# Leaving out the filler products on TensorE while a mixture-of-experts layer routes its tokens

## The chip, the cores and the metric

The kernel runs on one core of a Trainium2 chip. The metric is the time of one execution on the device, in microseconds (us). A core has a matrix engine (TensorE, PE in the profile, with its weight loads as PEld), three engines for elementwise work (VectorE or DVE, ScalarE or ACT, GpSimd or POOL), a queue that mainly issues transfers (SyncE or SP) and 16 DMA engines. TensorE's clock is granted at one of two levels, 1.2 or 2.4 GHz; the profile gives the granted clock of any stretch as a share of the higher one, so 0.50 is the lower level.

## The reference, cut to what matters

Two layers run on 512 tokens of width 1024, in float32. Each layer has a token mixer and then a mixture of experts, which is the part that matters here:

```python
def hierarchical_moe(h, w_group, b_group, w_expert, b_expert, w1, w3, w2):
    t = h.reshape(-1, d)
    g_prob = jax.nn.softmax((t @ w_group + b_group), axis=-1)
    g_val, g_idx = lax.top_k(g_prob, 1)                     # one of 4 groups
    e_logits = (t @ w_expert + b_expert).reshape(-1, 4, 4)
    in_group = jnp.take_along_axis(e_logits, g_idx[:, :, None], axis=1)[:, 0]
    e_val, e_idx = lax.top_k(in_group, 2)                   # two of its 4 experts
    ...
    hid = jax.nn.silu(jnp.einsum('td,edf->tef', t, w1)) * jnp.einsum('td,edf->tef', t, w3)
    out = jnp.einsum('tef,efd->td', hid * combine[..., None], w2)
```

Only the two chosen experts of a token have a weight other than zero in `combine`, so the kernel computes only these.

## The kernel before

The program is written out by hand, one stream of instructions for each engine, with semaphores between them; nothing reorders it. Each layer's mixture of experts (`moe(l)`, l = 0 and 1) goes through these steps, and each is a wait for the one before it.

1. **Router.** TensorE multiplies the normed tokens with the router's weights and adds up the partial products (L817), which gives the logits.
2. **Ranks.** VectorE finds the chosen experts in some fifteen small steps. TensorE then adds up, with four small products (L1065 to L1069), which place each token takes within its expert's rows.
3. **Row indices.** VectorE works out the slots from the ranks and writes eight one-hot matrices `R`; TensorE multiplies each with a matrix `Bm` of 23 columns (L1075, recorded under the helper's line L738) and so gets, for each of 23 blocks of 128 rows, the tokens that belong there. VectorE turns them into integers (L2070) and signals `d_idx`.
4. **Gather.** GpSimd waits for `d_idx` and issues one indirect DMA for each block (L696), which fetches the token rows from HBM into `xg`. It issues the first two at once, the others as buffers come free.
5. **Blocks.** For each block b TensorE transposes the gathered rows (`turn_rows`, L1087, two halves of four), VectorE and ScalarE scale one half each into `xgT` (L2094, L1543), and TensorE multiplies with the experts' first two matrices (`up`, 32 products of 512 columns, under L738), later with the third (`down`). A block of the first kind holds two experts, in two halves of 64 rows. SyncE reloads a weight slot once `up` or `down` of the block that used it is done (semaphores `pe_h` and `pe_o`). GpSimd at last gathers the results, and VectorE adds them to the residual.

Between these steps stand nine filler products in each layer, which have no part in the result: the function `busy(n)` multiplies the identity with a matrix of ones into PSUM bank 7, where the next real product starts afresh. Two stand behind the router (ahead of the wait for the choices, `d_m`), one behind the ranks (ahead of the wait for `R`, `d_r`), and six behind the row indices, ahead of

```python
                busy(6)
                pe.wait_ge(sem(f"d_idx.{l}"), count(f"d_idx.{l}", 1))
                turn_rows(0)
                up(0)
                turn_rows(1)
```

Each is recorded as two matrix instructions and two weight loads, all under L1049.

The part of TensorE's program that the change touches:

Of the kernel before, what the change touches and what calls it, by code (L numbers as in the profile page):

```python
# [24 lines left out]
P = 128  # L25
# [83 lines left out]
def build(nc, t):  # L109
    with ExitStack() as ctx:  # L110
        def sb(name, shape, dt=F32):
            return ctx.enter_context(nc.sbuf_tensor(name, shape, dt))
# [3 lines left out]
        def sem(name):  # L116

            if name.split(".")[0] not in BY_LAYER:
                name = name.split(".")[0]
            name = SECOND_LIFE.get(name, (name, 0))[0]  # L120
            if name not in sems:
                sems[name] = ctx.enter_context(nc.semaphore(name.replace(".", "_l")))
            return sems[name]

        def count(name, value):

            base, _, use = name.partition(".")
            if use and base in BY_LAYER:
                value = value + SECOND_LIFE.get(name, (name, 0))[1]
            elif use:  # L130
                value = value + (int(use) - (base == "x_up")) * PER_USE[base]
            return value + (base in CREDIT)
# [55 lines left out]
        bank = [ctx.enter_context(nc.psum_tensor(f"bank{i}", [P, 512], F32)) for i in range(8)]  # L188
# [8 lines left out]
        ident = sb("ident", [P, P])  # L197
# [3 lines left out]
        ones = sb("ones", [P, P])  # L201
# [172 lines left out]
        def rep(ap, n):  # L374

            return ap.unsqueeze(1).broadcast_to([ap.shape[0], n, ap.shape[1]])
# [358 lines left out]
        def _(pe):  # L735
# [307 lines left out]
            tile_out(1, 1)  # L1043
            gate(1, (2, 3))

            def busy(n, b=7):

                for _ in range(n):
                    pe.matmul(bank[b][:].rearrange("p (a q) -> p a q", q=P), ident[:], rep(ones[:], 4), start=True, stop=True)  # L1049

            def moe(l):
                i = 1 + 2 * l
                pe.wait_ge(sem(f"rt_in.{l}"), count(f"rt_in.{l}", 80))
# [2 lines left out]
                if l == 0:  # L1056
# [2 lines left out]
                narrow_tokens(router_bank(l), rtw, slice(3 * P, SEQ), normed_columns(i)).then_inc(sem("pe_parts"), 1)  # L1059
                narrow_sum(2 + 2 * l, bank[4], rt_parts, slice(0, NG + NE)).then_inc(sem(f"pe_rt.{l}"), 1)  # L1060

                busy(2)
                pe.wait_ge(sem(f"d_m.{l}"), count(f"d_m.{l}", 1))
                ranks = bank[5][:, 0:2 * NT * NE]
                pe.matmul(ranks, ones[:], row_base.rearrange("p c e t -> p (c e t)"), start=True, stop=False)  # L1065
# [3 lines left out]
                pe.matmul(bank[5][:, 2 * NT * NE:2 * NT * NE + NE], ones[:], incl[:, :, NT - 1], start=True, stop=True  # L1069
                          ).then_inc(sem(f"pe_rank.{l}"), 1)  # L1070

                busy(1)
                for n in range(2 * NT):
                    pe.wait_ge(sem(f"d_r.{l}"), count(f"d_r.{l}", n + 1))
                    last = mm(bank[6][:, 0:NB], R[:, n, :], Bm[:, n, :], n, 2 * NT)  # L1075
# [48 lines left out]
                def down(n):  # L1124
# [8 lines left out]
                                          w2s[s][:, k, hh * 512:(hh + 1) * 512], k, 2)  # L1133
                    last.then_inc(sem(f"pe_o.{l}"), 1)

                busy(6)
                pe.wait_ge(sem(f"d_idx.{l}"), count(f"d_idx.{l}", 1))
                turn_rows(0)
                up(0)
# [17 lines left out]
                for first_ob in range(SURE, OVER, 5):  # L1157
                    with filled(pe, filling, first_ob):
                        for ob in range(first_ob, first_ob + 5):
                            with filled(pe, filling, ob):  # L1160
# [7 lines left out]
                                down(NP + ob)  # L1168

            moe(0)  # L1170


# [45 lines left out]
            for tt in range(NT):  # L1218
# [5 lines left out]
                for i in range(3):  # L1224
                    for k in range(KD):
                        n = 512 if i < 2 or tt < 2 else KVH * HD
# [94 lines left out]
            for tt in range(NT):  # L1321
                turn_tile(3, tt)
                if tt == 2:
                    gate(3, (2, 3))
            moe(1)


# [1005 lines left out]
```

## Time and profile before

| | us |
|---|---|
| median of 3 runs (1312.93 to 1314.85) | 1314.01 |
| the profiled execution | 1310.76 |
| its span, first to last instruction | 1308.9 |
| mean granted TensorE clock over the span | 0.970 |

The profiled execution's time holds its span and 1.9 us around it. It is one execution, and 3.25 us below the median of the others. In all views the times count from the span's first instruction. In a line of the timeline the first number is the start, the second the time from the first to the last end of a run of like instructions (`x8` is eight of them), then engine, line, operation and tiles; in square brackets stands how long the engine was idle before, and for whom. Matrix instructions overlap: their ends are modelled.

### The profile page before, as it was taken

What the parts mean: (1) busy time and instruction counts of PE and PEld (TensorE: products, weight loads), DVE (VectorE), ACT (ScalarE), POOL (GpSimd) and SP (SyncE); (2) the same over time, 40 slices, a digit from 0 to 9 for tenths busy, and PEclk for the clock granted to TensorE, in tenths of its full rate; (3) what the DMA queues carried; (4) which work ended last, traced back from release to release, by engine and by line L of the source; (5) the groups of instructions that cost most, each with busy time, mean ns of one, the idle gap of its engine ahead of it and who ended that gap; (6) DMA issues with size and microseconds to landing.
All of it is one profiled execution on the core that took longest, in us unless ns stands there. A gap on an engine that the chain in (4) does not pass through costs nothing.

```text
span 1308.9 us, 15046 instructions
## 1 busy us (share of the span) xinstructions
PE 1189.5 (91%) x4903; PEld 638.3 (49%) x4903; DVE 645.2 (49%) x1372; ACT 376.2 (29%) x954; POOL 186.1 (14%) x281
## 2 busy tenths in 40 slices
PE   5999999999999999978999939999889897899990
PEld 3566665656666554444344424433554444344440
DVE  2367668667676643463233251068755425322223
ACT  2144444444443320021122122112264532121110
POOL 1012232323232330001000030011200000100002
PEclk9999999999999999998999969999989999999996
DMA  9941992643724625785999866000380015799976
GB/s 327 326 128 49 350 304 72 241 157 108 248 97 167 258 80 205 297 330 190 412 421 421 354 211 233 1 0 1 83 303 1 1 72 218 281 416 420 420 309 227
DMA packets 102714, 285.94 MB, mean 218 GB/s; under 512 B 18224, under 2 KB 51296, under 8 KB 86384
## 3 DMA queue, kind: packets, MB, share of 16 engines
q1 hardware_dynamic: 82816, 245.65, 49.9%
q10 hardware_dynamic: 13776, 22.57, 5.2%
q0 software_dynamic: 6048, 16.79, 3.6%
q8 instruction: 39, 0.64, 0.2%
q14 instruction: 35, 0.29, 0.1%
HBM read 270.24 MB, written 27.85 MB: 228 GB/s over the span
## 4 chain that ended last, share of the span: by engine, by line
PE 74%; DVE 8%; DMA 6%; ACT 3%; DVEq 3%; issue 2%; SPq 2%; POOL 1%; ACTq 1%; POOLq 0%
PE bank L738 60%; DMA wts<-in_moe_w 2%; PE bank L909 2%; PE bank L1200 2%; DVE work L1707 1%; DMA work<-in_ada_w 1%; ACT xn L1658 1%; PE bank L1087 1%; DMA work<-slot_rows,work 1%; DVE wts L1707 1%; PE bank L1251 1%; PE bank L1049 1%; DVE xn L2255 1%; SPq L453 1%; PE bank L1264 1%
## 5 line engine op out<-in xcount | busy, mean ns | idle before, releaser
L738 PE MATMUL bank<-wts 128*128 128x512 f32 (+1 forms) x1312 | 458.8, 501 | 0.5 <-DVE work L1707 0.5
L738 PE MATMUL bank<-wts,work 128*128 128x512 f32 (+1 forms) x1088 | 376.1, 595 | 14.8 <-DVEq L2096 6.8
L738 PEld LDWEIGHTS bank<-wts 128*128 128x128 f32 x1312 | 243.7, 190 | 178.5 <-issue 163.4
L738 PEld LDWEIGHTS bank<-wts,work 128*128 128x128 f32 (+1 forms) x1088 | 148.8, 166 | 216.1 <-issue 200.6
L1707 DVE SCALAR_TENSOR_TENSOR work<-work,bank 128x256 f32<-128x256 f32 x58 | 24.3, 419 | 183.8 <-ACT work L1552 162.8
L1334 ACT ACTIVATE work<-bank 128x512 f32<-128x512 f32 (+2 forms) x120 | 62.8, 538 | 167.0 <-PE bank L738 125.4
L738 PE MATMUL bank<-work 128*64 128x512 f32 (+2 forms) x336 | 104.8, 576 | 6.6 <-DVE work L2065 4.9
L1707 DVE SCALAR_TENSOR_TENSOR work<-work 128x512 f32<-128x512 f32 (+4 forms) x121 | 93.8, 776 | 27.9 <-ACT work L1621 20.5
L1707 DVE SCALAR_TENSOR_TENSOR wts<-wts,cond 128x1024 f32<-128x1024 f32 x68 | 87.8, 1292 | 4.1
L1552 ACT ACTIVATE work<-bank 128x256 f32<-128x256 f32 x26 | 10.0, 384 | 226.7 <-PE bank L738 226.7
L696 POOL DMA_INDIRECT work<-xn_rows,work x26 | 26.1, 1005 | 261.6 <-PE bank L1087 217.0
L738 PEld LDWEIGHTS bank<-work 128*64 128x64 f32 (+1 forms) x336 | 37.5, 159 | 36.9 <-issue 26.3
L660 POOL TENSOR_TENSOR work<-work 128x256 f32<-128x256 f32 x32 | 27.8, 868 | 170.2 <-DVE work L1929 126.6
L2113 DVE TENSOR_TENSOR work<-bank,work 128x512 f32<-128x512 f32 x26 | 18.0, 691 | 61.5 <-PE bank L738 61.5
L1543 ACT ACTIVATE work<-bank,modcol,acol 128x128 f32<-128x128 f32 x104 | 39.2, 457 | 26.0 <-PE bank L1087 26.0
L1658 ACT ACTIVATE xn<-xn,work 128x128 f32<-128x128 f32 (+3 forms) x64 | 35.1, 549 | 36.2 <-DVE work L2259 36.2
L1340 ACT ACTIVATE xn<-x_res 128x1024 f32<-128x1024 f32 x16 | 16.8, 1052 | 97.1 <-DVE x_res L1978 66.9
L622 POOL TENSOR_TENSOR rstd<-ssq,expo 128x1 f32<-128x1 f32 x16 | 9.2, 577 | 247.4 <-ACT ssq L1344 247.4
L2255 DVE CUSTOM_DVE_ANT_0 xn<-bank,work 128x128 f32<-128x128 f32 (+3 forms) x64 | 27.6, 487 | 33.8 <-PE bank L1251 33.8
L738 PE MATMUL bank<-xn,work 128*64 128x512 f32 x96 | 42.2, 592 | 0.0
L1464 ACT ACTIVATE work<-work 128x128 f32<-128x128 f32 x128 | 40.5, 387 | 0.9 <-DMA work<-running_sums 0.8
L1486 ACT ACTIVATE work<-work 128x256 f32<-128x256 f32 x32 | 13.4, 417 | 90.0 <-POOL work L662 90.0
(233 smaller groups left out, 1291.5 us busy)
## 6 DMA issues: line engine op xcount, KB each, us to landing
wts<-in_moe_w SPq DMA_DIRECT2D x90, 1024.0 KB, 23.1
wts<-in_ada_w SPq DMA_DIRECT2D x10, 4096.0 KB, 13.3
work<-in_moe_w SPq DMA_DIRECT2D x24, 1024.0 KB, 24.5
wts<-in_ssd_w_in SPq DMA_DIRECT2D x15, 1024.0 KB, 11.3
slot_rows<-work ACTq DMA_DIRECT2D x26, 512.0 KB, 7.8
xn<-in_moe_w SPq DMA_DIRECT2D x12, 1024.0 KB, 16.1
wts<-in_ssd_w_in SPq DMA_DIRECT2D x16, 512.0 KB, 12.4
work<-running_sums ACTq DMA_DIRECT2D x32, 256.0 KB, 3.6
```

The source lines that it names most:

```text
L660: pool.tensor_tensor(yb, yb, skip, ALU.add)
L696: pool.indirect_dma_start(xg[b % 2], None, xn_dram[l], bass.IndirectOffsetOnAxis(ap=idx[:, BLOCK_AT[b]:BLOCK_AT[b] + 1], axis=0), bounds_c ...
L738: return pe.matmul(out, lhsT, rhs, start=(k == 0), stop=(k == n - 1))
L909: last = pe.matmul(bank[6][:, h * HD:(h + 1) * HD], wmat[:, h, :], xdt[:, h * HD:(h + 1) * HD], start=True, stop=True)
L1200: pe.matmul(bank[6 + n % 2][:, 0:w], qiT[rows, h // 2, tt * P:(tt + 1) * P], kiT[rows, 0:w], start=True, stop=True).then_inc(sem("pe_is"), 1)
L1334: return act.activation(out, in_, ACT.Copy)
L1464: act.activation(sums[j % 2][:, h, :], sums[j % 2][:, h, :], ACT.Relu, bias=gacs[par][:, j, h:h + 1], scale=-1.0)
L1543: act.activation(xgT[par][:, 4 + k, :], bank[1][:, k * P:(k + 1) * P], ACT.Identity, bias=modcol[:, 3 * i, 4 + k:5 + k], scale=acol[:, i, ...
L1658: act.activation(Sm[u % 2][:, i, 0:w], Sm[u % 2][:, i, 0:w], ACT.Exp, bias=nmx[:, kv, i:i + 1], accum_out=rsum[:, tt % 2, 4 * kv + i:4 * k ...
L1707: return dve.scalar_tensor_tensor(out=out, in0=a, scalar=s, in1=b, op0=op0, op1=op1)
L2113: dve.tensor_tensor(yo[par][:, 0:512], bank[6][:], gatebc[:, 0:512], ALU.mult)
L2255: dve.tensor_tensor_reduce(out=Sm[u % 2][:, i, 0:w], in0=bank[i][:, 0:w], in1=sel[:, tt, 0:w], scale=HD ** -0.5, scalar=-3e38, op0=ALU.add ...
```

## The change

The function `busy` and its three calls in each layer's `moe` are removed from TensorE's program, that is nine products a layer and eighteen in all. Nothing else is edited; no wait, no semaphore and no transfer changes.

```diff
-            def busy(n, b=7):
-
-                for _ in range(n):
-                    pe.matmul(bank[b][:].rearrange("p (a q) -> p a q", q=P), ident[:], rep(ones[:], 4), start=True, stop=True)
-
             def moe(l):
...
                 narrow_sum(2 + 2 * l, bank[4], rt_parts, slice(0, NG + NE)).then_inc(sem(f"pe_rt.{l}"), 1)
 
-                busy(2)
                 pe.wait_ge(sem(f"d_m.{l}"), count(f"d_m.{l}", 1))
...
                           ).then_inc(sem(f"pe_rank.{l}"), 1)
 
-                busy(1)
                 for n in range(2 * NT):
...
-                busy(6)
                 pe.wait_ge(sem(f"d_idx.{l}"), count(f"d_idx.{l}", 1))
                 turn_rows(0)
                 up(0)
```

## Rows read from the trace of the kernel before

**Rows 1.** The page, chain that ended last: its shares by engine.

```profile
PE 74%; DVE 8%; DMA 6%; ACT 3%; DVEq 3%; issue 2%; SPq 2%; POOL 1%; ACTq 1%; POOLq 0%
```

**Rows 2.** Instructions of one line, L1049: nanoseconds min/median/max, first and last start.

```profile
L1049 PE MATMUL bank<-ones,ident x36: 592/592/1201, 579.1 to 1119.6; 128*128 128x512 f32 x36
```

**Rows 3.** The chain in order of time, both layers: start, us, what.

```profile
593.83 7.34 PE bank L1049 x12
...
1112.98 7.18 PE bank L1049 x12
```

**Rows 4.** Timeline of layer 0's routing and first block.

```profile
579.12 1.96 PE L1049 MATMUL bank<-ones,ident 128*128 128x512 f32 x4
...
584.63 0.79 PE L1065 MATMUL bank<-work,ones 128*128 128x128 f32 x2 [3.55 <-DVE work L2036]
...
586.07 0.45 PE L1069 MATMUL bank<-work,ones 128*128 128x16 f32 x2
...
590.22 3.61 PE L738 MATMUL bank<-work 128*128 128x23 f32 x16 [1.81 <-DVE work L2065]
...
593.66 7.52 PE L1049 MATMUL bank<-ones,ident 128*128 128x512 f32 x12
...
595.06 1.27 POOL L696 DMA_INDIRECT work<-xn_rows,work  x1 [23.23 <-DVEq L2071]
...
601.01 1.05 PE L1087 MATMUL bank<-ident,work 128*128 128x128 f32 x8
...
602.16 1.50 ACT L1543 ACTIVATE work<-bank,modcol,acol 128x128 f32<-128x128 f32 x4 [7.00 <-PE bank L1087]
...
603.79 7.09 PE L738 MATMUL bank<-wts,work 128*64 128x512 f32 x32 [1.73 <-DVEq L2096]
```

**Rows 5.** Timeline of the same steps in layer 1.

```profile
1099.86 1.96 PE L1049 MATMUL bank<-ones,ident 128*128 128x512 f32 x4
...
1104.47 0.49 PE L1065 MATMUL bank<-work,ones 128*128 128x128 f32 x2 [2.65 <-DVE work L2036]
...
1105.24 0.29 PE L1069 MATMUL bank<-work,ones 128*128 128x16 f32 x2
...
1109.59 3.38 PE L738 MATMUL bank<-work 128*128 128x23 f32 x16 [3.10 <-DVE work L2065]
...
1112.80 7.36 PE L1049 MATMUL bank<-ones,ident 128*128 128x512 f32 x12
...
1114.10 1.11 POOL L696 DMA_INDIRECT work<-xn_rows,work  x1 [20.71 <-DVEq L2071]
...
1120.00 1.05 PE L1087 MATMUL bank<-ident,work 128*128 128x128 f32 x8
```

**Rows 6.** Windows (PEclk, the granted clock, is third from the end), layer 0.

```profile
584.00:584.50 0.50, 0.00 (x0) 0.00 (x0) 0.42 (x2) 0.00 (x0) 0.00 (x0) 0.79 1.08 459
...
597.50:598.00 0.50, 0.50 (x1) 0.05 (x1) 0.50 (x2) 0.00 (x0) 0.13 (x1) 0.56 0.66 221
```

**Rows 7.** Windows, layer 1.

```profile
1109.50:1110.00 0.50, 0.41 (x3) 0.41 (x4) 0.50 (x4) 0.00 (x0) 0.00 (x0) 0.94 0.00 0
```

```profile
1116.50:1117.00 0.50, 0.50 (x3) 0.20 (x2) 0.50 (x2) 0.00 (x0) 0.01 (x1) 0.74 0.01 0
```

**Rows 8.** First gather of layer 0, then of layer 1: issue to landing.

```profile
DMA to landing us min/median/max: 4.6/4.6/4.6
```

```profile
DMA to landing us min/median/max: 2.8/2.8/2.8
```

**Rows 9.** Timeline, TensorE alone: the transposes between the layers.

```profile
780.50 1.97 PE L781 MATMUL bank<-ident,xn 128*128 128x128 f32 x8 [1.25 <-DVE xn L1743]
785.21 1.97 PE L781 MATMUL bank<-ident,xn 128*128 128x128 f32 x8 [2.73 <-DVE xn L1743]
787.60 1.78 PE L781 MATMUL bank<-ident,xn 128*128 128x128 f32 x8 [0.42 <-DVE xn L1743]
```

**Rows 10.** Windows there.

```profile
789.00:789.50 0.50, 0.38 (x3) 0.14 (x1) 0.08 (x1) 0.40 (x3) 0.00 (x0) 0.92 1.03 389
```

**Rows 11.** Windows around the end of `up(0)` (last two: DMA share, GB/s).

```profile
608.00:612.00 4.00, 3.97 (x22) 1.83 (x18) 0.59 (x2) 0.38 (x1) 0.00 (x0) 1.00 0.00 0
```

```profile
1126.00:1130.00 4.00, 4.00 (x19) 1.42 (x16) 0.00 (x0) 0.10 (x1) 0.00 (x0) 1.00 0.31 123
...
1140.00:1150.00 10.00, 10.00 (x52) 3.91 (x52) 3.41 (x8) 2.02 (x6) 0.99 (x1) 1.00 1.01 402
```

## The prediction, made before the changed kernel ran

> **What bounds the kernel now.** I read the page first. The chain that ended last lies on TensorE for 74% [rows 1], so what holds up TensorE is likely to hold up the end. The question is whether the fillers do. The list of one line's instructions gives 36 filler records of 592 ns median, the longest 1201 ns [rows 2]: 18 products of two records, some at half clock. The chain in order of time then answers for twelve of the 18: the six products ahead of the first gathered block lie on it in both layers, for 7.34 and 7.18 us [rows 3]. That is what the change seems to offer, 14.5 us, and most of it isn't there, for two reasons that the timeline and the windows show.
>
> The first is the gather. TensorE can't transpose block 0 before its rows are in. GpSimd issues the gather of layer 0 at 595.06 [rows 4] and it lands 4.6 us later [rows 8], at 599.66; the transposes start at 601.01. So the fillers hold back only the last 601.01 - 599.66 = 1.35 us. In layer 1 it is 1114.10 + 2.8 = 1116.90 against 1120.00 [rows 5, 8]: 3.10 us. Together 4.45 us.
>
> The second is the clock. In the window 584.0 to 584.5 it averages 0.79 [rows 6]: at 1.00 for 0.29 us and at 0.50 from then on, so it fell to 1.2 GHz at 584.29, 3.2 us after the last of the first two fillers had ended (579.12 + 1.96 = 581.08) [rows 4]. The row indices' products, from 590.22 on, did not bring it back. It rose at 597.94 (0.56 in 597.5 to 598.0 leaves 0.06 us at 1.00) [rows 6], 4.28 us after the six fillers had begun at 593.66 [rows 4]. In layer 1 it fell at 1109.94 and rose at 1116.76 [rows 7], 3.96 us after the fillers began at 1112.80 [rows 5]. So block 0 finds 2.4 GHz only because the fillers have run.
>
> **The change part by part.** I take each part in both layers, as a shift of the end of `up(0)`.
>
> The two fillers behind the router and the one behind the ranks stand beside VectorE's choice of experts: TensorE is idle again before the ranks, for 3.55 us in layer 0 [rows 4] and from 1101.82 to 1104.47, 2.65 us, in layer 1 [rows 5]. Their own time costs and saves nothing. What they do is hold the clock. In layer 0 they didn't: the four rank products ran at half clock, 584.63 to 586.52, 1.89 us. In layer 1 they did: 1104.47 to 1105.53, 1.06 us. Without them the pause in layer 1 runs from about 1099.9 to 1104.47, 4.6 us, longer than the 3.2 us after which the clock fell in layer 0, so I charge layer 1 the difference, 0.83 us, and for the row indices, which then run at half clock from their start, 3.61 - 3.38 = 0.23 us [rows 4, 5]. Sum +1.06 us, in layer 1 alone. From below it is 0, if the clock holds over 4.6 us; from above another 1.06 us in layer 0, since in executions where layer 0's clock now holds as layer 1's does, layer 0 loses it too. VectorE's steps wait for these products, and the index signal, the gather and all behind it move along.
>
> The six fillers go. TensorE waits for the gather instead, and block 0 is transposed 1.35 us earlier in layer 0 and 3.10 us earlier in layer 1 (before the 1.06 above). These are the gains. They meet three prices.
>
> The eight transposes take 1.05 us at full clock [rows 4, 5]. At half clock, eight of the same shape took 1.97 us [rows 9]. ScalarE, which scales the second half, starts 0.10 us behind their end, and `up(0)` starts 0.13 us after ScalarE is done (602.16 + 1.50 = 603.66 against 603.79) [rows 4], so the whole difference counts: +0.92 us a layer.
>
> `up(0)` takes 7.09 us at full clock [rows 4], in 32 products of 512 columns. At half clock they go half as fast, so a stretch of X us at half clock costs X/2. No row shows `up` at half clock, so X must be bounded. From below: 1.4 us, the time between the start of the last run of transposes at 787.60 and the rise at about 789.04 (0.92 in 789.0 to 789.5 is 0.42 us at 1.00) [rows 9, 10], if the transposes of block 0 count for as much. From above: the whole stretch from the row indices to the rise, 597.94 - 590.22 = 7.72 and 1116.76 - 1109.59 = 7.17 us, 7.45 in the mean, if those products counted toward the rise. The nearest rows are the fillers themselves, products of 512 columns without a break: 4.28 and 3.96 us. `up(0)` stands behind a pause, from the end of the transposes to its own start (602.06 to 603.79, 1.7 us), where the fillers had work right ahead; so I take half a microsecond more, X = 4.6 us, and +2.3 us a layer.
>
> The sum: layer 0 -1.35 + 0.92 + 2.3 = +1.87 us; layer 1 -3.10 + 1.06 + 0.92 + 2.3 = +1.18 us; together +3.05 us.
>
> Does all of it reach the end? The end of `up(0)` lets SyncE reload the first weight slots. In layer 0 the DMA engines moved nothing from 608 to 612, in layer 1 their share was down to 0.31 from 1126 to 1130, and once `up(0)` was done they were busy throughout (1.01 from 1140 to 1150) [rows 11]. So the weights can't run ahead while `up(0)` is late: TensorE's blocks and the transfers shift together, one for one. The gather for block 1 is issued with the first and has until the end of `up(0)`. In layer 1 SyncE's loads for expert 4 wait for the first gather and come 1.06 us later; the share of 0.31 ahead of `up(0)`'s end hides that.
>
> At one place a rule of the Trainium skill bears on this. The transposes at 785 to 789 are all that TensorE did before the clock rose at 789.04 [rows 9, 10]. The page "TensorE: Matmul & The Clock Gate", section "Part 4: PE-mode transpose", says the opposite, that transposes don't count as activity for the clock. The trace disagrees with that here. By the rule the transposes of block 0 would give `up(0)` no start, which speaks for the second rival below and a sum of +5.9 us; by the row they may shorten X, which speaks for the third.
>
> Added to the profiled execution's own time: 1310.76 + 3.05 = 1313.8 us. That execution lies 3.25 us under the median, and the shift belongs on the median as well: 1314.01 + 3.05 = 1317.1 us, 0.23% above. What a measurement of this kernel can tell from no change is about 0.2%, or 2.6 us, so this is just past it.
>
> **The rivals.**
> - *Late rise.* X is 7.45 us: only long unbroken work brings the clock back, and what comes before `up(0)` gives nothing. Then 3.73 us a layer in place of 2.3: +5.9 us, 1319.9 us. For it: the row indices were 3.6 us of unbroken work and no rise came with them. Against: the fillers' 512 columns needed some 4 us, counted alone.
> - *Early rise.* The transposes bring the rise near and X is 1.4 us, 0.7 a layer: -0.16 us with the 1.06, -1.2 without; with X = 3 us +1.4. About 1314.3 us, no change. For it: rows 9 and 10. Against: three runs of eight transposes stood there, from 780.5 on, block 0 has one, and a pause follows it.
> - *The gain is kept.* The other side: TensorE keeps or regains 2.4 GHz by the time of block 0's transposes, without fillers. Then the 4.45 us are saved, 1309.6 us. It decides where the half clock costs less than 1.35 us in layer 0 and 3.10 us in layer 1, that is where the clock stands at 1.00 when block 0 is transposed. Against: in both layers it stood at 0.50 before the six fillers began.
> - *It doesn't reach the end.* Transfers that lag anyway take the delay up: 1314.0 us. Against it rows 11; for it only that the DMA engines are saturated behind `up(0)`.
>
> **How the numbers follow.** The forecast, a rise some 4 to 6 us into `up(0)`, has 0.57; its own range is +2.0 to +4.6 us (by the terms above the sum is X - 1.55, so +2.05 to +4.05 for X between 3.6 and 5.6, and up to half of layer 0's possible 1.06 us on top), 1316.0 to 1318.6. The late rise has 0.12, the early one 0.20, the gain kept 0.06, the delay hidden 0.05. Slower by over 0.2% is the late rise and all of the forecast's range but some 0.09 at its foot: 0.60. Faster is the gain kept: 0.06. The rest, 0.34, is within 0.2%. The range for 8 in 10 leaves out the gain kept, the lower edge of the early rise and about half of the late one: 1312.4 to 1319.8 us.
>
> **What would show it right or wrong.** In the profile after, no line for the fillers; TensorE idle ahead of the first transposes, released by the gather's transfer; PEclk 0.50 from before the ranks to some 4.6 us into `up(0)`; transposes of about 1.97 us; `up(0)` of about 9.4 us in place of 7.09. The distance from the logits' end to the end of `up(0)` should grow by about 1.9 us in layer 0 and 1.2 in layer 1, and everything behind keep its length. I am wrong if PEclk is 1.00 when block 0 is transposed, if `up(0)` takes under 8 us or over 10.5, or if the stretch behind `up(0)` shrinks by what `up(0)` lost.

## The result, and the profile after

The changed kernel takes 1320.36 us (median of 5 runs, 1317.74 to 1322.86) against 1314.01 us. The ratio is 1.0043, with an interval of 1.0029 to 1.0058: 5.65 us slower, between 3.8 and 7.6. The profiled execution took 1318.35 us with a span of 1316.6 us and a mean granted clock of 0.955, where that of before had 0.970. The forecast of slower, by the half clock in block 0, held; its size, 3.05 us, was too small, and the median lies 0.6 us above the upper end of the range (before's median times the ratio, 1319.7 us, just inside).

The chain of the changed kernel by engine shows next to nothing: "issue", time in which an engine waited for nothing that the profile shows, has 3% in place of 2% [rows 1].

```profile
PE 74%; DVE 8%; DMA 6%; ACT 3%; DVEq 3%; issue 3%; SPq 2%; POOL 1%; ACTq 0%; POOLq 0%
```

The timeline shows it. All line numbers behind the removed code are lower by 5 to 8: L1059 was L1065, L1063 was L1069, L1080 was L1087. Layer 0 first, which answers to [rows 4]:

```profile
587.23 0.80 PE L1059 MATMUL bank<-work,ones 128*128 128x128 f32 x2 [4.57 <-DVE work L2028]
...
592.83 3.61 PE L738 MATMUL bank<-work 128*128 128x23 f32 x16 [3.71 <-DVE work L2057]
...
602.47 1.94 PE L1080 MATMUL bank<-ident,work 128*128 128x128 f32 x8 [6.03 <-DMA work<-xn_rows,work]
606.13 9.72 PE L738 MATMUL bank<-wts,work 128*64 128x512 f32 x32 [1.72 <-issue]
```

Then layer 1, as in [rows 5]:

```profile
1111.21 0.80 PE L1059 MATMUL bank<-work,ones 128*128 128x128 f32 x2 [4.47 <-DVE work L2028]
...
1112.65 0.45 PE L1063 MATMUL bank<-work,ones 128*128 128x16 f32 x2
1117.15 3.61 PE L738 MATMUL bank<-work 128*128 128x23 f32 x16 [4.05 <-DVE work L2057]
1125.25 1.94 PE L1080 MATMUL bank<-ident,work 128*128 128x128 f32 x8 [4.50 <-DMA work<-xn_rows,work]
1128.92 9.45 PE L738 MATMUL bank<-wts,work 128*64 128x512 f32 x32 [1.72 <-issue]
```

Where the six fillers stood, TensorE now waits for the gather's transfer, 6.03 and 4.50 us after the row indices. Then the transposes take 1.94 us in place of 1.05 and `up(0)` 9.72 and 9.45 us in place of 7.09. Layer 1's ranks take 1112.65 + 0.45 - 1111.21 = 1.89 us in place of 1.06. The chain in order of time has the gather where it had the fillers [rows 3]:

```profile
597.68 4.66 DMA work<-xn_rows,work
602.33 0.14 issue
602.47 1.10 PE bank L1080 x4
...
606.13 9.73 PE bank L738 x32
```

The windows (PEclk third from the end, then DMA share and GB/s) give the reason, for layer 0 and layer 1:

```profile
592.00:602.00 10.00, 3.61 (x16) 3.49 (x16) 7.69 (x25) 0.42 (x2) 2.26 (x2) 0.50 0.48 167
602.00:606.00 4.00, 1.94 (x8) 1.57 (x8) 1.37 (x4) 1.49 (x4) 0.82 (x1) 0.50 0.23 86
606.00:611.00 5.00, 4.87 (x12) 1.65 (x14) 0.00 (x0) 0.01 (x1) 0.16 (x1) 0.50 0.18 50
611.00:612.00 1.00, 1.00 (x6) 0.41 (x4) 0.00 (x0) 0.00 (x0) 0.00 (x0) 0.76 0.00 0
612.00:616.00 4.00, 4.00 (x20) 1.31 (x17) 0.00 (x0) 0.11 (x1) 0.00 (x0) 1.00 0.00 0
```

```profile
1133.00:1134.00 1.00, 1.00 (x6) 0.37 (x4) 0.00 (x0) 0.00 (x0) 0.00 (x0) 0.65 0.97 393
1134.00:1138.50 4.50, 4.50 (x23) 1.50 (x20) 0.00 (x0) 0.10 (x1) 0.00 (x0) 1.00 0.33 134
```

The clock is 0.50 from the row indices on and rises inside `up(0)`: at 611.48 in layer 0 (0.76 of the microsecond from 611 is 0.52 us at 1.00), 5.35 us after its start, and at 1133.70 in layer 1, 4.8 us after it. Up to `up(0)`'s end the DMA engines run dry as before (0.00, 0.33) [rows 11], so the delay passes to the end.

Measured from the start of VectorE's first step on the logits, the end of `up(0)` comes at 33.05 and 31.60 us, before at 30.66 and 29.81: +2.39 and +1.79, 4.2 us in all. But the spans differ by 7.7 us. The other 3.5 us lie outside the two routings: layer 0's logits start 2.6 us later, at 582.80 in place of 580.22, and the stretch between the layers is 1.75 us longer; the tail is 0.8 us shorter. The change touches nothing there, and the experiments had to say whether it has a hand in it.

### The profile page after: what moved, and what is told of

It is laid out like the page before. It is cut to its first block, busy times and chain, and to the rows that moved or that the text cites. A ratio compares the mean times of both kernels' runs of the same rounds, so it can differ in the third digit from the quotient of the medians.

```text
span 1316.6 us, 14974 instructions
## 1 busy us (share of the span) xinstructions
PE 1180.3 (90%) x4867; PEld 634.7 (48%) x4867; DVE 645.5 (49%) x1372; ACT 375.9 (29%) x954; POOL 185.7 (14%) x281
## 4 chain that ended last, share of the span: by engine, by line
PE 74%; DVE 8%; DMA 6%; ACT 3%; DVEq 3%; issue 3%; SPq 2%; POOL 1%; ACTq 0%; POOLq 0%
PE bank L738 60%; DMA wts<-in_moe_w 2%; PE bank L909 2%; PE bank L1192 2%; DVE work L1699 1%; PE bank L1080 1%; DMA work<-in_ada_w 1%; ACT xn L1650 1%; DVE wts L1699 1%; DMA work<-slot_rows,work 1%; PE bank L1243 1%; SPq L453 1%; DVE xn L2247 1%; PE bank L1256 1%; ACT work L1326 1%
## 5 line engine op out<-in xcount | busy, mean ns | idle before, releaser
L738 PE MATMUL bank<-wts,work 128*128 128x512 f32 (+1 forms) x1088 | 382.4, 606 | 14.9 <-issue 3.4
```

Of the source, the lines that this page charges most:

```text
L738: return pe.matmul(out, lhsT, rhs, start=(k == 0), stop=(k == n - 1))
```

## The experiments

Two theories. **Clock:** the fillers are worth what the granted clock does in the routing and in block 0, and the rest of the difference is chance of the single execution. **Elsewhere:** a part of the loss arises outside the two routings. A third, that fillers beside other engines' steps do nothing or only take time, is the rival for the single parts. All ratios are against the kernel before on the same chip (29 runs each time, medians 1312.92 us for the first four experiments and 1313.66 us for the next three); the differences in us are worked out from them.

**The changed kernel again.** No edit.

> The changed kernel once more, for a second profile of it. Clock theory: between the router's logits and the end of up(0) it is again some 2.4 us longer than before in layer 0 and 1.8 us in layer 1, with up(0) at 9.0 to 10.2 us in place of 7.09, in both layers; the 2.6 us that the first profile lost ahead of layer 0's routing and the 1.75 us between the layers are chance and differ this time. Rival (the loss lies elsewhere): those two losses come back at the same places. Either way the time is 4 to 6.5 us above the kernel before.

Ratio 1.0043 (1.0026 to 1.0060), the same. The routings end at 32.82 and 31.68 us (`up(0)` 9.66 and 9.54), as the clock theory has it. But layer 0's logits start at 582.83, again late, and the stretch between the layers is again long, 490.69 us. Both losses came back at the same places, which spoke for the rival; it was taken up with the last runs.

**Only the six left out.**

```diff
-                busy(6)
                 pe.wait_ge(sem(f"d_idx.{l}"), count(f"d_idx.{l}", 1))
```

> Only the six fillers ahead of the gathered block are left out, the two behind the router and the one behind the ranks stay. Clock theory: block 0 is transposed and multiplied at half clock, as in the changed kernel, but layer 1's ranks keep the full clock; +2.3 us in layer 0 and about +0.8 us in layer 1, together +3.1 us (1317.1 us). Rival (the gain is real and the three others cost the time): 2 to 4 us faster than before.

Ratio 1.0023 (1.0011 to 1.0035), +3.0 us (1.4 to 4.6): the size that was expected, and no gain. Layer 1's ranks kept the full clock, and block 0 found half clock in both layers; here layer 1:

```profile
1110.69 0.49 PE L1065 MATMUL bank<-work,ones 128*128 128x128 f32 x2 [2.65 <-DVE work L2035]
...
1123.52 1.94 PE L1087 MATMUL bank<-ident,work 128*128 128x128 f32 x8 [4.45 <-DMA work<-xn_rows,work]
1127.18 8.49 PE L738 MATMUL bank<-wts,work 128*64 128x512 f32 x32 [1.72 <-issue]
```

The split by layer was not the expected one. In this profile the end of `up(0)` came 32.52 us after the logits in layer 0 and 29.40 us in layer 1, +1.9 and -0.4 us against the first profile of before where +2.3 and +0.8 were expected: in layer 1 the clock rose 2.9 us after the start of `up(0)` and cost less there than the gain was worth. The two together are 1.5 us, half of the 3.0 us and just inside its interval.

**Only the other three left out.**

```diff
-                busy(2)
...
-                busy(1)
```

> Only the two fillers behind the router and the one behind the ranks are left out, the six stay. Clock theory: layer 1's ranks and row indices run at half clock, +1.06 us; in layer 0 they did so before in the profiled execution, so 0 to +1.06 us there; together +1.1 to +2.1 us. up(0) stays at 7.09 us. Rival (fillers beside VectorE's steps do nothing): 0.

Ratio 0.9995 (0.9980 to 1.0010): -0.7 us, between -2.6 and +1.3; the expected 1.1 us is inside the interval, 2.1 is not. The timeline of layer 1 shows where the loss went in this execution (L1064 is L1065 of before, L1085 is L1087):

```profile
1104.74 0.80 PE L1064 MATMUL bank<-work,ones 128*128 128x128 f32 x2 [4.46 <-DVE work L2034]
...
1110.69 3.61 PE L738 MATMUL bank<-work 128*128 128x23 f32 x16 [4.06 <-DVE work L2063]
1114.13 6.80 PE L1049 MATMUL bank<-ones,ident 128*128 128x512 f32 x12
1120.76 1.05 PE L1085 MATMUL bank<-ident,work 128*128 128x128 f32 x8
```

The ranks do run at half clock, and the six fillers start 13.81 us after the logits (at 1100.32) where they started 12.75 us after them before, 1.06 us later as foreseen. But they take 6.80 us in place of 7.36, because the clock rises sooner after their start, and the transposes lag by only 0.5 us. So here the six took up half of what the three lose. They don't always: in the second profile of before, shown with the last runs, layer 1's ranks run at half clock as well, the six stand there, and the transposes lag by all of 1.0 us. Without the six nothing takes it up, because the transposes then wait for the gather: 18.4 us after the logits in the changed kernel's four profiles, 17.25 in the kernel without the six alone.

**More fillers.**

```diff
-                busy(2)
+                busy(5)
...
-                busy(1)
+                busy(4)
...
-                busy(6)
+                busy(6 - 2 * l)
```

> More fillers in place of fewer: five behind the router, four behind the ranks, then six in layer 0 and four in layer 1, so that TensorE has work in nearly every pause of the routing. Clock theory: the clock stays at 1.00 from the router to up(0); ranks 1.06 us in both layers (-0.83 us in layer 0), row indices about 2.4 us in place of 3.6 and 3.4 (-1.2 and -1.0), and six or four fillers at full clock end before the gather has landed, so block 0 starts with the gather, a further 1.35 us earlier in layer 0 and 3.1 in layer 1: -3.4 and -4.1, together -7.5 us (about 1306.5 us). Rival (fillers only take time): the longer rows of fillers hold ranks and indices up, 0 to +3 us.

Ratio 0.9987 (0.9969 to 1.0005), -1.7 us in place of -7.5, with runs from 1305.02 to 1318.15. The size was a miss. In the profile layer 1 did all that was expected (`up(0)` ends 26.57 us after the logits, before 29.81). Layer 0 kept the clock up to block 0's transposes and lost it in the pause behind them; `up(0)` began at 602.36:

```profile
602.00:604.00 2.00, 1.64 (x4) 0.59 (x6) 0.00 (x0) 0.24 (x1) 0.40 (x1) 0.56 0.35 88
604.00:606.00 2.00, 2.00 (x8) 0.70 (x6) 0.00 (x0) 0.00 (x0) 0.00 (x0) 0.59 0.08 29
```

so `up(0)` took 8.70 us there. The pauses left were enough for the clock to fall in this execution. It took 1307.79 us, and what the slower ones met was not profiled.

**More fillers, and none of the pauses left.**

```diff
-                busy(2)
+                busy(6 - l)
...
-                busy(1)
+                busy(4)
...
-                busy(6)
+                busy(7 - 2 * l)
                 pe.wait_ge(sem(f"d_idx.{l}"), count(f"d_idx.{l}", 1))
                 turn_rows(0)
+                busy(2)
                 up(0)
```

> As the kernel with more fillers, with the pauses that were left in it filled as well: six and five products behind the router (layer 0 and 1), four behind the ranks, seven and five behind the row indices, and two more between the transposes of block 0 and up(0), where the clock had fallen in layer 0 of the kernel with more fillers. Clock theory: 1.00 from the router to the end of up(0) in both layers, up(0) 7.09 us in both, its end 2.8 us earlier against the logits than before in layer 0 and 3.2 in layer 1: -6 us against the profiled execution of before, about -5 against its median, with a narrower spread than the 13 us of the kernel with more fillers. Rival (the spread and the lost gain come from elsewhere): about -1.4 us again, spread of 10 us or more.

Ratio 0.9965 (0.9948 to 0.9982): 1308.34 us against 1313.66, 4.6 us faster than before and the best kernel here. In the windows over both routings the clock never falls:

```profile
578.00:610.00 32.00, 30.22 (x118) 15.19 (x118) 18.00 (x69) 3.23 (x10) 3.25 (x3) 1.00 0.53 199
1098.00:1128.00 30.00, 27.85 (x120) 14.07 (x112) 15.89 (x59) 3.21 (x9) 3.09 (x3) 1.00 0.61 234
```

```profile
589.67 2.19 PE L738 MATMUL bank<-work 128*128 128x23 f32 x16 [0.17 <-DVE work L2066]
591.71 6.25 PE L1049 MATMUL bank<-ones,ident 128*128 128x512 f32 x14
598.41 1.13 PE L1087 MATMUL bank<-ident,work 128*128 128x128 f32 x8 [0.45 <-DMA work<-xn_rows,work]
599.38 1.88 PE L1049 MATMUL bank<-ones,ident 128*128 128x512 f32 x4
601.27 7.09 PE L738 MATMUL bank<-wts,work 128*64 128x512 f32 x32
```

The row indices take 2.19 us in place of 3.61, fourteen filler records 6.25 us where twelve took 7.52, and the transposes wait only for the gather. The routings end at 27.87 and 26.56 us, 2.8 and 3.25 earlier than in the first profile of before. Three of its 12 runs (1311.38, 1314.04, 1316.55) are still apart from the other nine (1305.93 to 1308.72); what happened in them was not profiled, and the spread of 10.6 us is hardly the narrower one that was expected.

**One layer at a time.** With `busy(2 * l)`, `busy(l)` and `busy(6 * l)` layer 0 has no fillers, with `busy(2 - 2 * l)`, `busy(1 - l)` and `busy(6 - 6 * l)` layer 1 has none.

> All nine fillers are left out in layer 0 alone. If the two layers simply add up: the end of up(0) in layer 0 comes 2.2 to 2.4 us later against the logits than in the profiled execution of before, layer 1 stays; +2.3 us, and up to +3.5 if layer 0 of before often keeps the full clock over its ranks where its profiled execution did not.

> All nine fillers are left out in layer 1 alone. Layers that add up: +1.8 to +1.9 us, up to +2.5 with layer 1's own chances; with the other kernel (layer 0 alone) it sums to the 5.6 us of the changed kernel. If the sum falls short by 1.5 us or more, something outside the two routings is in the change's time.

Ratios 1.0019 (1.0006 to 1.0033) and 1.0015 (1.0001 to 1.0028): +2.5 and +2.0 us, together 4.5 of the 5.65 us; the 1.1 us that are missing are within the intervals. The end of `up(0)` against the logits came at 32.58 us in layer 0 of the first and at 32.13 us in layer 1 of the second, and at 29.81 and 30.43 us in the layers that kept their fillers.

**Profiles of both kernels, for the part outside the routings.** No edits.

> The kernel before, for a second profile. Chance theory: the drop of the clock that the changed kernel's profiles show at 454 us, ahead of both routings, can be found or missing here as well, and layer 0's ranks can run at full clock (1.06 us) here where the first profile had them at half (1.89). If it is all as in the first profile, nothing is decided by it.

> The changed kernel, third profile. Chance theory: from the logits to the end of up(0) 32.0 to 33.5 us in layer 0 and 31.0 to 32.5 in layer 1, as in its first two; ahead of layer 0's logits and between the layers it differs by up to 2.5 us from profile to profile. Rival (the change costs time outside the two routings): 582.8 us to layer 0's logits in every profile of it, against less in most profiles of before.

> The kernel before, third profile. Chance theory: layer 0's logits between 580.2 and 582.9 us, the two routings together 60.4 to 61.6 us. Rival: 580.2 us again in this and the next, the second profile being the odd one.

> The changed kernel, fourth profile, with the same two expectations as the third.

> The kernel before, fourth profile, with the same two expectations as its third.

From the four profiles of each (the time, then us from the timelines: start of layer 0's logits; logits to the end of `up(0)` in layers 0 and 1; from the one end to layer 1's logits):

| | time | to logits 0 | routing 0 | routing 1 | between |
|---|---|---|---|---|---|
| before | 1310.76 | 580.22 | 30.66 | 29.81 | 489.17 |
| | 1315.97 | 582.66 | 30.72 | 30.85 | 491.65 |
| | 1314.00 | 581.73 | 30.39 | 29.82 | 492.31 |
| | 1314.16 | 581.81 | 30.52 | 29.86 | 492.10 |
| after | 1318.35 | 582.80 | 33.05 | 31.60 | 490.92 |
| | 1318.33 | 582.83 | 32.82 | 31.68 | 490.69 |
| | 1319.74 | 581.77 | 32.40 | 31.51 | 493.65 |
| | 1318.14 | 582.81 | 32.92 | 31.56 | 490.85 |

The routings never overlap; the other two columns do. The rival had 582.8 us to layer 0's logits in every profile of the changed kernel; its third has 581.77. Two expectations for the kernel before were missed: its routings together took 60.2 and 60.4 us in the third and fourth profile, under and at the foot of the range of 60.4 to 61.6, and layer 0's ranks ran at half clock in all four.

Over the means the change costs 2.22 us in layer 0 and 1.50 in layer 1, 3.7 us, and the times differ by 4.9 us; of the rest 0.9 us lie ahead of the first logits. The second profile of before has the drop of the clock ahead of the routings that three profiles of the changed kernel have, and the third of the changed kernel has none. First the second profile of before, then the third of the changed kernel:

```profile
440.00:460.00 20.00, 17.57 (x69) 10.24 (x68) 11.12 (x21) 6.53 (x19) 6.84 (x10) 0.91 1.02 401
```

```profile
440.00:460.00 20.00, 17.57 (x74) 10.81 (x74) 11.74 (x23) 6.53 (x19) 7.56 (x10) 1.00 1.01 399
```

That drop costs 1.7 us in either kernel: from the product at L836, 27 to 29 us into the span, to the router's sixteen products of 384 columns (L805) at some 575 us it is 545.5 to 545.7 us in the four profiles without the drop and 547.2 us in the four with it. Which of the two an execution gets shows 430 us ahead of it, in the sixteen transposes of L763, 25 us into the span, at about which the clock rises for the first time. Eight such transposes take 1.05 us at 1.00 and 1.94 us at 0.50, so 1.97 us for sixteen means that it had risen ahead of them, some 3.7 us that it rose behind them, and a time between that it rose on the way. Here the first three profiles of before:

```profile
24.79 1.97 PE L763 MATMUL bank<-ident,xn 128*128 128x128 f32 x16
```

```profile
25.45 2.73 PE L763 MATMUL bank<-ident,xn 128*128 128x128 f32 x16
```

```profile
25.27 3.68 PE L763 MATMUL bank<-ident,xn 128*128 128x128 f32 x16
```

Over all fourteen profiles of this case they took 1.97 us in four and 3.60 to 3.68 us in four others, and none of these eight has the drop; they took 2.73 to 3.28 us in six, and all six have it. Among the six is the kernel that keeps all its fillers in layer 0, among the eight the one that has none there. The first filler, present or left out, comes 550 us later. So the drop goes with how the clock started in that execution and not with the fillers, and "elsewhere" has no ground in these profiles. Whether the changed kernel meets that start more often, three of four against one of four, eight profiles can't say; 5.65 - 3.7 = 1.9 us of the median's distance stay unassigned, about as much as the interval is wide to one side.

The second profile of before also has layer 1's ranks at half clock (1.89 us, routing 30.85), with all fillers in place:

```profile
1109.46 0.80 PE L1065 MATMUL bank<-work,ones 128*128 128x128 f32 x2 [2.66 <-DVE work L2036]
...
1118.85 7.32 PE L1049 MATMUL bank<-ones,ident 128*128 128x512 f32 x12
1126.00 1.06 PE L1087 MATMUL bank<-ident,work 128*128 128x128 f32 x8
```

## Why the prediction came out as it did

- **The gains.** 1.35 and 3.10 us were forecast from the end of the gather. Over the four profiles of each, the transposes start 1.08 us earlier in layer 0 and 1.79 us in layer 1 (forecast 3.10 - 1.06 = 2.04). The step left out that TensorE starts some 0.14 us after the landing, and its landing of 2.8 us in layer 1 was the shortest of all: the others were 3.1 to 3.3 us. Right in kind, 0.27 and 0.25 us too large. The second figure is flattered by the second profile of before, where layer 1 had lost 1 us to the clock already; against the other three the gain is 1.54 us, 0.50 less than forecast, which is the 0.14 us and the longer landing.
- **The three fillers beside VectorE's steps.** Layer 1's ranks at half clock in all four profiles after, 1.89 us, and the gather's issue 15.11 us behind the logits in place of 14.05: +1.06 us, as forecast. The forecast did not see that the kernel before pays it too in some executions (one of four profiles, in layer 1), nor that the six can take up a part of it (half, in the third experiment). The further 1.06 us that it allowed for layer 0 never came: the ranks there ran at half clock in all four profiles of before.
- **The transposes at half clock.** 1.94 us forecast as 1.97; from their start to `up(0)` 3.66 us in place of 2.78, +0.88 for the forecast's 0.92.
- **`up(0)` at half clock.** 2.3 us a layer was forecast from X = 4.6 us. `up(0)` took 9.00 to 9.72 us in eight cases, 9.5 in the mean, so 2.4 us and X = 4.8 us. The fillers, 4.0 to 4.3 us in the first profile of before and 3.7 to 4.5 in all four, were the right row. That the pause ahead of `up(0)` is the reason for the half microsecond above it is not shown: behind the same pause the clock rose 2.9 us after the start of `up(0)` in layer 1 of the kernel without the six and 5.8 us in its layer 0. The rivals of a late and an early rise (X of 7.45 and 1.4) both fell.
- **The gain is kept** fell: PEclk was 0.50 when block 0 was transposed in every profile without the six. With the clock held up by more fillers the gain does come, -4.6 us, which shows by the opposite edit that the clock decides.
- **It doesn't reach the end** fell: from layer 1's end of `up(0)` to the span's end the two kernels take 178.3 and 178.4 us in the mean of four, and from layer 0's end of `up(0)` to layer 1's logits 491.3 and 491.5.
- **Two slips that change nothing.** A mean of 0.92 over the window from 789.0 puts the rise at 789.08 and not at 789.04, so the lower bound of X is 1.5 us; and the rival with +5.9 us is the first of the list and the early rise the second, not the second and third.

So the sum of 3.05 us by its steps was 3.7 us by theirs: the gains were mis-sized by 0.5 us, the half clock by 0.2. The rest of the way to 5.65 us is in none of the steps and stays open. The range allowed for unknown costs of the change, and not for drops of 1.7 us elsewhere that one execution meets and another doesn't; the first profile of before, on which all terms rest, had met none, its clock had risen early (the transposes of L763 took 1.97 us, and layer 0's logits started 1.5 us ahead of those of the third profile), and it lay 3.2 us under its median.

## What to carry to other kernels

A filler product on the critical chain may be worth more than it takes: ask in which clock the work behind it will run, and price that from the granted clock of the same stretch, before counting the filler's time as a gain. If fillers hold the clock, fill every pause on the way, the one ahead of the first large product included, and size each so that it ends before the wait that it covers; half-filled, each six took over 7 us in the kernel before, a good part of it at half clock, and with every pause filled the kernel was 4.6 us faster. Where a single profile lies far from the median, take several of both kernels and compare them stretch by stretch before giving a difference to the change.

## What the runs showed of the hardware

- The products for the row indices, 3.6 us without a break, did not bring the clock back in any profile in which they began at 0.50. The six fillers and `up(0)` did, between 2.8 us (1114.13 to 1116.96, the six in the kernel without the three) and 5.8 us after their start (605.43 to 611.22, layer 0 of the kernel without the six).
- The clock's falls are not a property of the program alone. The same instructions around 454 us ran at 1.00 throughout in four of the eight profiles of the two kernels and lost 1.7 us in the other four, and layer 1's ranks ran at either level under the same fillers. The drop at 454 us went with how long the transposes of L763 took 430 us earlier, in all fourteen profiles.
- The clock could fall ahead of the first fillers, as early as the router's own products: in layer 0 of the kernel without the six it fell at 580.50, so the two behind the router took 3.76 us in place of 1.96. The router's last products (L817) took 1.90 us in place of 1.07 there, and in three of the four profiles of the changed kernel.

```profile
582.56 3.76 PE L1049 MATMUL bank<-ones,ident 128*128 128x512 f32 x4
...
592.87 2.76 PE L738 MATMUL bank<-work 128*128 128x23 f32 x16 [1.91 <-DVE work L2064]
```

It rose at 590.74, so the row indices began at full clock, and it fell again at 594.15, on the way through them.
